# A hybrid decoder layer on eight cores: the order of the first transfers and the first two key tiles

## The chip, the cores and the metric

One Trainium2 chip, eight cores. The program runs on all eight at once, each core works on 64 of the 512 tokens, and no core talks to another. Time is device time in microseconds of the slowest core. Three runs of the kernel before gave 362.07, 362.29 and 363.26 us, median 362.29 us.

## The reference

One post-norm decoder layer in float32, 512 tokens, width 1024. Its first sub-layer is what the change touches:

```python
proj = x @ w_in
qkv, z, a, b, q_n, kv6, g_n, gate_a, gate_b = jnp.split(proj, split_pts, axis=-1)
qkv = jax.nn.silu(causal_dwconv(qkv, conv_w))
...
g = -jnp.exp(a_log) * jax.nn.softplus(a + dt_bias)
beta = jax.nn.sigmoid(b)
o_a = gated_delta_rule(qg, kg, vg, g, beta)
...
o_b = nsa_attention(q_n, kv6, g_n, positions, ...)
y = jax.nn.sigmoid(gate_a) * (o_a @ w_up_gdn) + jax.nn.sigmoid(gate_b) * (o_b @ w_up_nsa)
x = layer_norm(DN_ALPHA * x + y @ w_mix_out, ln1_g, ln1_b)
```

After it come cross-attention into 256 memory tokens and a SwiGLU feed-forward part of width 2816, each with its own layer norm. Keys and values of the first sub-layer are needed for all 512 tokens on each core, everything else for the core's own 64.

## The kernel before, in words

**Window tiles.** Keys, values and the six projections of the sparse attention are 14 tiles of 128 output columns (four key heads, four value heads, six others) over a window of 512 tokens. x comes transposed as `xraw`, eight chunks of 128 input channels by 512 tokens. For accuracy each float is split in two parts that TensorE takes at full rate: `xh` and `xl` of x, `whi` and `wlo` of a tile's weights. ScalarE writes the high part by a copy with rounding, VectorE (for x and tiles 0 and 1) or GpSimd (later tiles) subtracts it from the original for the low part. A tile is then eight chunks times three products (lines 472 to 474) into bank n mod 2, in `window_tile`. Its result is copied out by ScalarE in `tile_out`: key and value tiles go to `pads`, from where VectorE runs the causal convolution (`conv`, lines 1252 to 1264). `tile_out(n)` also makes the high part of tile n + 2.

**Buffers.** `pads` and `xraw` share memory, so VectorE zeroes the pads (line 1234) only when TensorE has read `xraw` for the last time, in the second of the two `window_gates`. These multiply x with the 20 small columns (a, b and the sparse attention's gates) into bank 2. `whi` and `wlo` hold two tiles each.

**Transfers.** SyncE issues all transfers of the opening in one queue, in the order of its program (lines 369 to 382): half of the first weights load (a load is 1 MB, two tiles), the gate weights, x in three parts (chunks 0 and 1, 2 to 4, 5 to 7), the second half, then small inputs (113 vectors, the positions copied to all partitions, a_log, dt_bias), the second weights load, a table of constants, the core's own columns of x, and the stream of weights. Weights pass through 18 slots of 8 KB a partition; a load into a used slot waits until what it held is read. Every engine runs its own program in order, and semaphores join them; the order of work is written out by hand.

**TensorE's order.** Eight products on zeros, tile 0 with the first gates amid it, the second gates, tiles 1 and 2, a transposition of the 113 vectors, tiles 3 and 4, and so on with own projections between. In VectorE's order the sines and cosines of the positions (lines 1240 to 1250) and the convolutions stand behind the zeroing of the pads; they need the table, the positions and the vectors.

**The last stage.** The down projection (line 952) is 88 products over eleven loads `ffn_down`, then a layer norm and the store.

The lines that the prediction speaks of:

```python
1232             dve.wait_ge(x_lo, KD)
1233             dve.wait_ge(abg_t, 1)
1234             dve.memset(pads[:, :, 0:16], 0.0).then_inc(pads_zero, 1)
```

## Time and profile before

| | |
|---|---|
| median of three runs | 362.29 us |
| profiled execution | 363.83 us |
| span of its slowest core (3) | 362.1 us |
| spans of all cores | 352.1 to 362.1 us |
| busy on core 3: TensorE products, VectorE, ScalarE, GpSimd | 330.3, 163.5, 111.6, 40.6 us |
| DMA | 94.51 MB, 261 GB/s in the mean |

The busy share in tenths, the granted clock and the transfers in 40 slices of 9.05 us:

```profile
PE   6396999999999999999999999899999899998673
DVE  0341999998583395868789631300230300010003
PEclk9569999999999999999999999999999999999999
DMA  6819984455639283895608299999999999999990
GB/s 101 258 72 291 353 355 176 152 199 226 220 138 363 98 345 120 252 409 185 232 13 347 83 318 319 324 335 346 339 342 342 346 322 322 307 343 347 351 418 33
```

A digit is the busy share of a slice in tenths, 9 is 90% or more; PEclk is the clock that TensorE was granted, in tenths of 2.4 GHz. A core's span runs from its first to its last instruction; the execution's own time is 1.7 us longer than the longest span. In the rows further down a time is counted from the start of the span.

### The profile page before, as it was taken

Reading aid. Unit: us, or ns where it says so; the run is one execution under the profiler, and the core shown is the slowest. Engines: PE = TensorE matmul, PEld = TensorE weight load, DVE = VectorE, ACT = ScalarE, POOL = GpSimd, SP = SyncE. Lnnn points to the kernel's source line nnn. Section 1 sums busy time; section 2 is a strip of 40 time slices with the busy share of each in tenths; the row PEclk is TensorE's granted clock in tenths of the full one; section 3 lists DMA queues with packets and bytes.
Section 4 is the critical chain, followed back from the end, with each engine's and each line's share of the span. In section 5 each row is a group of like instructions: output and inputs, shape, how many; then the busy total and the mean of one; then the engine's idle time right before and its main releaser. Section 6 shows DMA issues by size and latency. Waiting matters only on the chain.

```text
span 362.1 us, 4932 instructions; the slowest of 8 cores (352.1 to 362.1 us)
## 1 busy us (share of the span) xinstructions
PE 330.3 (91%) x2053; PEld 201.5 (56%) x2053; DVE 163.5 (45%) x337; ACT 111.6 (31%) x205; POOL 40.6 (11%) x30
## 2 busy tenths in 40 slices
PE   6396999999999999999999999899999899998673
PEld 5255867666666775777689863335784333333120
DVE  0341999998583395868789631300230300010003
ACT  2323352745564302765144130114303200013000
POOL 0003432222222221211010000000000000000000
PEclk9569999999999999999999999999999999999999
DMA  6819984455639283895608299999999999999990
GB/s 101 258 72 291 353 355 176 152 199 226 220 138 363 98 345 120 252 409 185 232 13 347 83 318 319 324 335 346 339 342 342 346 322 322 307 343 347 351 418 33
DMA packets 15656, 94.51 MB, mean 261 GB/s; under 512 B 2913, under 2 KB 3538, under 8 KB 5522
## 3 DMA queue, kind: packets, MB, share of 16 engines
q1 hardware_dynamic: 14978, 90.27, 72.7%
q0 software_dynamic: 656, 3.93, 3.0%
q8 instruction: 16, 0.26, 0.3%
q14 instruction: 6, 0.05, 0.0%
HBM read 93.93 MB, written 0.26 MB: 260 GB/s over the span
## 4 chain that ended last, share of the span: by engine, by line
PE 67%; DMA 12%; DVE 9%; SPq 5%; ACT 3%; POOL 1%; issue 1%; DVEq 0%
PE banks L482 13%; DMA slot<-ffn_down 9%; PE banks L932 7%; PE banks L472 6%; PE banks L474 6%; PE banks L473 6%; DMA slot<-stream 3%; SPq L375 3%; PE banks L937 2%; PE banks L884 2%; PE banks L868 2%; PE banks L914 2%; PE banks L742 2%; DVE Xinv L1502 1%; POOL wlo L417 1%; PE banks L522 1%
## 5 line engine op out<-in xcount | busy, mean ns | idle before, releaser
L472 PE MATMUL banks<-xh,wlo 128*128 128x512 f32 x112 | 46.3, 414 | 9.9 <-DVE xl L1230 7.1
L473 PE MATMUL banks<-xl,whi 128*128 128x512 f32 x112 | 44.9, 401 | 0.0
L474 PE MATMUL banks<-xh,whi 128*128 128x512 f32 x112 | 44.9, 401 | 0.0
L417 POOL TENSOR_TENSOR wlo<-slot,whi 128x1024 fp32r<-128x1024 f32 x12 | 30.0, 2506 | 96.0 <-ACT whi L974 96.0
L472 PEld LDWEIGHTS banks<-xh,wlo 128*128 128x128 f32 x112 | 21.6, 193 | 19.2 <-issue 10.5
L932 PE MATMUL banks<-slot,xnT 128*64 128x512 f32 x128 | 28.9, 593 | 0.1
L952 PE MATMUL banks<-slot,hT 128*64 128x512 f32 x88 | 20.8, 601 | 6.7 <-DMA slot<-ffn_down 6.7
L1563 DVE BATCH_NORM_STATS2 small<-banks 128x6 f32<-128x512 f32 x3 | 2.1, 699 | 51.4 <-PE banks L952 29.0
L1259 DVE SCALAR_TENSOR_TENSOR kvT<-pads,vecT,kvT 128x512 f32<-128x512 f32 x24 | 24.2, 1007 | 0.9
L474 PEld LDWEIGHTS banks<-xh,whi 128*128 128x128 f32 x112 | 21.7, 194 | 4.9
L473 PEld LDWEIGHTS banks<-xl,whi 128*128 128x128 f32 x112 | 21.8, 194 | 4.2
L482 PE MATMUL banks<-slot,xo 128*64 128x512 f32 x96 | 22.6, 602 | 0.0
L1603 DVE TENSOR_TENSOR hH<-silu_t,banks 128x512 f32<-128x512 f32 (+1 forms) x3 | 1.8, 639 | 37.9 <-PE banks L932 37.3
L932 PEld LDWEIGHTS banks<-slot,xnT 128*64 128x64 f32 x128 | 9.1, 137 | 16.5 <-issue 16.2
L952 PEld LDWEIGHTS banks<-slot,hT 128*64 128x64 f32 x88 | 5.6, 136 | 21.7 <-DMA slot<-ffn_down 14.0
L974 ACT ACTIVATE whi<-slot 128x1024 fp32r<-128x1024 f32 x14 | 14.7, 1050 | 9.3 <-DMA slot<-stream 9.3
L1165 ACT ACTIVATE small<-small,cst 128x1 f32<-128x1 f32 x3 | 0.9, 295 | 44.4 <-DVE small L1569 44.4
L482 PE MATMUL banks<-slot,yT 128*64 128x512 f32 x64 | 14.2, 595 | 0.2 <-ACT yT L1157 0.2
L985 ACT ACTIVATE nsaT<-banks 128x512 f32<-128x512 f32 x6 | 3.6, 594 | 31.7 <-PE banks L474 31.7
L1209 ACT ACTIVATE silu_t<-banks 128x512 f32<-128x512 f32 (+1 forms) x3 | 1.6, 560 | 35.3 <-PE banks L932 33.4
L482 PEld LDWEIGHTS banks<-slot,xo 128*64 128x64 f32 x96 | 6.1, 136 | 11.1 <-issue 11.0
L983 ACT ACTIVATE pads<-banks 128x512 f32<-128x512 f32 x8 | 4.7, 592 | 22.9 <-PE banks L474 16.2
(321 smaller groups left out, 543.1 us busy)
## 6 DMA issues: line engine op xcount, KB each, us to landing
slot<-stream SPq DMA_DIRECT2D x48, 1024.0 KB, 9.5
slot<-ffn_main SPq DMA_DIRECT2D x16, 1024.0 KB, 20.7
slot<-ffn_down SPq DMA_DIRECT2D x11, 1024.0 KB, 30.9
slot<-ffn_rest SPq DMA_DIRECT2D x8, 768.0 KB, 21.8
xraw<-xT SPq DMA_DIRECT2D x2, 768.0 KB, 14.7
...
```

The source lines that it names most:

```text
L375: sp.dma_start(posi[:, :], pos[0].partition_broadcast(P)).then_inc(small_loaded, 16)
L417: pool.tensor_tensor(wlo[:, n % 2, :], slots[at][:, (n % 2) * KD * P:(n % 2 + 1) * KD * P], whi[:, n % 2, :].bitcast(F32), ALU.subtract).t ...
L472: mm(ps, wlo[:, n % 2, c], xh[:, k, :], start=k == 0, stop=False)
L473: mm(ps, whi[:, n % 2, c], xl[:, k, :], start=False, stop=False)
L474: last = mm(ps, whi[:, n % 2, c], xh[:, k, :], start=False, stop=k == KD - 1)
L482: last = mm(pb[bank][head(hf, T), :], lhsT(2 * i + k), w[:, 1024 * k + 512 * hf:1024 * k + 512 * hf + 512], start=i == first and k == 0, s ...
L742: last = mm(to, a, even(Xinv[:, h, chunk(c)], l), start=True, stop=True)
L868: last = mm(pb[4 + g][:, 0:ML], qkT[:, k, 2 * g:2 * g + 2, :].rearrange("p h t -> p (h t)"), mT[:, k, :], start=k == 0, stop=k == KD - 1)
L932: last = mm(pb[FF_BANK[i][b]][head(hf, T), :], x, w[:, 1024 * b + 512 * hf:1024 * b + 512 * hf + 512], start=k == 0, stop=k == KD - 1)
L952: last = mm(pb[7][head(hf, T), :], hT[:, j, f, :], w[:, 1024 * f + 512 * hf:1024 * f + 512 * hf + 512], start=False, stop=j == JF - 1 and ...
L974: act.activation(whi[:, n % 2, :], slots[SLOT[at]][:, (n % 2) * KD * P:(n % 2 + 1) * KD * P], ACT.Copy).then_inc(w_hi, 1)
L1259: ins = dve.scalar_tensor_tensor(out=kvT[:, n, :], in0=pads[:, n % 4, 13 + tap:13 + tap + S], scalar=vecT[:, c:c + 1], in1=kvT[:, n, :], o ...
```

## The change

It does five things.

1. The 113 vectors (convolution taps, position embeddings, norm weight), a_log and dt_bias are columns of the constant table, already laid out by partition. Their transfers, the transposition of the vectors and its copy are gone. The table has 2194 columns, before 2073.
2. The core's own 67 columns of x are copied on chip by GpSimd out of `xraw`, once all of x has landed, and no longer transferred.
3. x comes in four parts (chunks 0 and 1, 2 to 4, 5 and 6, 7). The second half of the first weights load comes right behind the first part, the gate weights behind the second, and the second weights load ahead of positions and table.
4. Tiles 0 and 1 are worked together, by groups of chunks (two, two, then one at a time), both gates follow them, and tile 2 has buffers of its own (`whi_2`, `wlo_2`), its low part being made by VectorE.
5. TensorE opens with 17 products on zeros.

```diff
-C_END = C_GROUPS + 20
+C_VEC, C_DTB, C_ALOG = C_GROUPS + 20, C_GROUPS + 20 + 113, C_GROUPS + 20 + 117
+C_END = C_ALOG + 4
...
-X_PARTS = (0, 2, 5, 8)
+X_PARTS = (0, 2, 5, 7, 8)
...
+        whi_2 = reg("whi_2", [P, KD * P], AT + 48 + 28 + 32, F32R)
+        wlo_2 = reg("wlo_2", [P, KD * P], AT + 48 + 28 + 36, F32R)
...
+        def w_buffers(n):
+            return (whi_2[:, :], wlo_2[:, :]) if n == 2 else (whi[:, n % 2, :], wlo[:, n % 2, :])
...
             sp.dma_start(slots[0][:, 0:D], stream[0][:, 0:D]).then_inc(first_loaded, 16)
+            def x_part(n):
+                sp.dma_start(xraw[:, X_PARTS[n]:X_PARTS[n + 1], :], xT[:, X_PARTS[n]:X_PARTS[n + 1], :]).then_inc(x_loaded[n], 16)
+
+            x_part(0)
+            sp.dma_start(slots[0][:, D:2 * D], stream[0][:, D:2 * D]).then_inc(slot_loaded[0], 16)
+            x_part(1)
             sp.dma_start(abg_w[:, :, :], w_abg).then_inc(abg_loaded, 16)
-            for n in range(3):
-                sp.dma_start(xraw[:, X_PARTS[n]:X_PARTS[n + 1], :], xT[:, X_PARTS[n]:X_PARTS[n + 1], :]).then_inc(x_loaded[n], 16)
-            sp.dma_start(slots[0][:, D:2 * D], stream[0][:, D:2 * D]).then_inc(slot_loaded[0], 16)
-            sp.dma_start(vec[:, :], vecs).then_inc(small_loaded, 16)
-            sp.dma_start(posi[:, :], pos[0].partition_broadcast(P)).then_inc(small_loaded, 16)
-            sp.dma_start(alog, a_log[0].partition_broadcast(P)).then_inc(small_loaded, 16)
-            sp.dma_start(dtb, dt_bias[0].partition_broadcast(P)).then_inc(small_loaded, 16)
+            x_part(2)
+            x_part(3)
             load(1)
+            sp.dma_start(posi[:, :], pos[0].partition_broadcast(P)).then_inc(pos_loaded, 16)
             sp.dma_start(cst[:, :], table).then_inc(cst_loaded, 16)
-            sp.dma_start(xo[:, :, :], xT[:, :, OWN - GDN_CONV + 1:S]).then_inc(own_loaded, 16)
+            load(2)
             sp.dma_start(w2s[:, :, :], w2).then_inc(own_loaded, 16)
-            loads(("win", 2), ("gb", 3))
+            loads(("q", 0), ("gb", 3))
...
-            for n in range(2, N_WIN):
+            for part_of_x in range(4):
+                pool.wait_ge(x_loaded[part_of_x], 16)
+            pool.tensor_copy(xo[:, :, :], xraw[:, :, OWN - GDN_CONV + 1:S]).then_inc(own_cut, 1)
+            for n in range(3, N_WIN):
                 pool.wait_ge(w_hi, n + 1)
-                if n == 2:
-                    pool.wait_ge(w_lo, 2)
+                if n == 3:
+                    pool.wait_ge(w_lo, 3)
...
+            def window_step(n, k):
+
+                (hi, lo), c, ps = w_buffers(n), chunk(k), pb[n % 2]
+                mm(ps, lo[:, c], xh[:, k, :], start=k == 0, stop=False)
+                mm(ps, hi[:, c], xl[:, k, :], start=False, stop=False)
+                last = mm(ps, hi[:, c], xh[:, k, :], start=False, stop=k == KD - 1)
+                if k == KD - 1:
+                    last.then_inc(win_ps, 1)
+
+            def first_tiles():
+
+
+                for first, end in ((0, 2), (2, 4), (4, 5), (5, 6), (6, 7), (7, 8)):
+                    pe.wait_ge(x_lo, end)
+                    for n in range(2):
+                        if first == 0:
+                            pe.wait_ge(w_lo, n + 1)
+                        for k in range(first, end):
+                            window_step(n, k)
+
             def window_tile(n):
 
                 pe.wait_ge(w_lo, n + 1)
-                if n >= 2:
-                    pe.wait_ge(win_out, n - 1)
+                pe.wait_ge(win_out, n - 1)
                 for k in range(KD):
-                    if n == 0:
-                        if k == X_PARTS[2]:
-                            window_gates(0)
-                        pe.wait_ge(x_lo, k + 1)
-                    c, ps = chunk(k), pb[n % 2]
-                    mm(ps, wlo[:, n % 2, c], xh[:, k, :], start=k == 0, stop=False)
-                    mm(ps, whi[:, n % 2, c], xl[:, k, :], start=False, stop=False)
-                    last = mm(ps, whi[:, n % 2, c], xh[:, k, :], start=False, stop=k == KD - 1)
-                last.then_inc(win_ps, 1)
+                    window_step(n, k)
...
-            for _ in range(8):
+            for _ in range(17):
                 mm(pb[7][:, 0:256], zeros[:, 0:P], zeros[:, :], start=True, stop=True)
-            window_tile(0)
+            first_tiles()
+            window_gates(0)
             window_gates(1).then_inc(abg_t, 1)
-            window_tile(1)
             window_tile(2)
-            pe.wait_ge(cst_loaded, 16)
-            pe.wait_ge(small_loaded, SMALL)
-            turn(pb[3][:, 0:113], vec[:, :], ident[0:113, 0:113]).then_inc(vec_ps, 1)
             window_tile(3)
             window_tile(4)
-            pe.wait_ge(own_loaded, 32)
+            pe.wait_ge(own_cut, 1)
             own_load("q", 0)
             pe.wait_ge(abg_tcopied, 1)
-            pe.wait_ge(vec_done, 1)
+            pe.wait_ge(cst_loaded, 16)
...
-                w_high(n + 2)
+                if n:
+                    w_high(n + 2)
 
             w_high(0)
             for k in range(KD):
+                if k == X_PARTS[1]:
+                    w_high(1)
                 act.wait_ge(x_loaded[sum(k >= first for first in X_PARTS[1:])], 16)
                 act.activation(xh[:, k, :], xraw[:, k, :], ACT.Copy).then_inc(x_hi, 1)
-            w_high(1)
+            w_high(2)
+            tile_out(0)
+            tile_out(1)
             act.wait_ge(abg_t, 1)
-            tile_out(0)
             act.activation(abgT[:, :], pb[2], ACT.Copy).then_inc(abg_tcopied, 1)
-            tile_out(1)
             tile_out(2)
-            act.wait_ge(vec_ps, 1)
-            act.activation(vecT[:, :], pb[3][:, 0:113], ACT.Copy).then_inc(vec_done, 1)
             act.wait_ge(cst_loaded, 16)
             act.activation(ones_r[:, :], ones, ACT.Copy).then_inc(ones_done, 1)
...
             def w_low(n):
                 dve.wait_ge(w_hi, n + 1)
-                dve.tensor_tensor(wlo[:, n, :], slots[0][:, n * D:(n + 1) * D], whi[:, n, :].bitcast(F32),
+                hi, lo = w_buffers(n)
+                dve.tensor_tensor(lo, slots[SLOT[PLACE["win", n // 2]]][:, (n % 2) * D:(n % 2 + 1) * D], hi.bitcast(F32),
                                   ALU.subtract).then_inc(w_lo, 1)
 
             w_low(0)
             for k in range(KD):
+                if k == X_PARTS[1]:
+                    w_low(1)
                 dve.wait_ge(x_hi, k + 1)
                 dve.tensor_tensor(xl[:, k, :], xraw[:, k, :], xh[:, k, :].bitcast(F32), ALU.subtract).then_inc(x_lo, 1)
-            w_low(1)
+            w_low(2)
             dve.wait_ge(x_lo, KD)
             dve.wait_ge(abg_t, 1)
+            dve.wait_ge(own_cut, 1)
             dve.memset(pads[:, :, 0:16], 0.0).then_inc(pads_zero, 1)
 
 
-            dve.wait_ge(small_loaded, SMALL)
+            dve.wait_ge(pos_loaded, 16)
...
-            dve.wait_ge(vec_done, 1)
             conv(0)
...
-def constant_table(core):
+def constant_table(core, vecs, dt_bias, a_log):
 
     t = np.zeros((P, C_END), np.float32)
+    t[:, C_VEC:C_VEC + 113] = vecs.T
+    t[:, C_DTB:C_DTB + 4], t[:, C_ALOG:C_ALOG + 4] = dt_bias, a_log
```

SyncE's queue from its first transfer on, before (`slot_143` is the first slot, `slot_144` the second):

```order
L369 DMA slot_143<-stream 128x1024
L370 DMA abg_w<-w_abg 128x256
L372 DMA xraw<-xT 128x1024
L372 DMA xraw<-xT 128x1536 x2
L373 DMA slot_143<-stream 128x1024
L374 DMA vec<-vecs 113x128
L375 DMA posi<-pos 128x512
L376 DMA small<-a_log 128x4
L377 DMA small<-dt_bias 128x4
L363 DMA slot_144<-stream 128x2048
L379 DMA cst<-table 128x2073
L380 DMA xo<-xT 128x8x67
L381 DMA w2s<-w 128x256
L363 DMA slot_145<-stream 128x2048
```

and now:

```order
L373 DMA slot_143<-stream 128x1024
L375 DMA xraw<-xT 128x1024
L378 DMA slot_143<-stream 128x1024
L375 DMA xraw<-xT 128x1536
L380 DMA abg_w<-w_abg 128x256
L375 DMA xraw<-xT 128x1024
L375 DMA xraw<-xT 128x512
L367 DMA slot_144<-stream 128x2048
L384 DMA posi<-pos 128x512
L385 DMA cst<-table 128x2194
L367 DMA slot_145<-stream 128x2048
L387 DMA w2s<-w 128x256
L367 DMA slot_146<-stream 128x2048
```

The second half of the first load moved from fifth to third place, the second load from tenth to eighth, ahead of positions and table; vectors, a_log, dt_bias and own columns left the queue.

ScalarE from its first high part on, before (`whi` high parts of weights, `xh` of x, `pads` copies of finished tiles):

```order
L974 ACTIVATE whi<-slot_143 128x1024
L991 ACTIVATE xh<-xraw 128x512 x8
L974 ACTIVATE whi<-slot_143 128x1024
L983 ACTIVATE pads<-banks 128x512
L974 ACTIVATE whi<-slot_144 128x1024
L995 ACTIVATE abgT<-banks 128x512
L983 ACTIVATE pads<-banks 128x512
L974 ACTIVATE whi<-slot_144 128x1024
```

and now:

```order
L991 ACTIVATE whi<-slot_143 128x1024
L1011 ACTIVATE xh<-xraw 128x512 x2
L991 ACTIVATE whi<-slot_143 128x1024
L1011 ACTIVATE xh<-xraw 128x512 x6
L991 ACTIVATE whi_58<-slot_144 128x1024
L1000 ACTIVATE pads<-banks 128x512 x2
L991 ACTIVATE whi<-slot_144 128x1024
L1016 ACTIVATE abgT<-banks 128x512
L1000 ACTIVATE pads<-banks 128x512
```

Three high parts of weights are made before the first tile is copied out, and the two first tiles are copied out one after the other.

TensorE around the gates (`abg_w`), before, where tile 0 goes on behind the first four:

```order
L473 MATMUL banks<-xl,whi 128x512
L474 MATMUL banks<-xh,whi 128x512
L472 MATMUL banks<-xh,wlo 128x512
L473 MATMUL banks<-xl,whi 128x512
L474 MATMUL banks<-xh,whi 128x512
L458 MATMUL banks<-xraw,abg_w 32x512 x4
L472 MATMUL banks<-xh,wlo 128x512
L473 MATMUL banks<-xl,whi 128x512
```

and now, with all eight products of the gates between the end of tiles 0 and 1 and the start of tile 2:

```order
L474 MATMUL banks<-xl,whi 128x512
L475 MATMUL banks<-xh,whi 128x512
L473 MATMUL banks<-xh,wlo 128x512
L474 MATMUL banks<-xl,whi 128x512
L475 MATMUL banks<-xh,whi 128x512
L467 MATMUL banks<-xraw,abg_w 32x512 x8
L473 MATMUL banks<-xh,wlo_59 128x512
L474 MATMUL banks<-xl,whi_58 128x512
```

Before, tile 1 stood between the last gate product and tile 2; now nothing does.

## Rows read from the trace of the kernel before

**Rows 1.** Spans and clocks of cores 1 to 3.

```profile
core 1: 357.4 us, clock 0.988
core 2: 352.1 us, clock 0.998
core 3: 362.1 us, clock 0.980
```

**Rows 2.** Chain of waits, core 3, 0 to 36 us (start, length, what).

```profile
7.85 9.05 SPq L375
...
19.68 12.11 DMA slot<-stream
...
31.80 1.07 ACT whi L974
...
32.95 2.36 POOL wlo L417
```

**Rows 3.** Timeline of TensorE, core 3 (start, length, line, out<-in, idle before).

```profile
1.26 6.31 PE L576 MATMUL banks<-zeros 128*128 128x256 f32 x16 [1.26 <-DVE zeros L1220]
14.19 0.76 PE L472 MATMUL banks<-xh,wlo 128*128 128x512 f32 x1 [6.62 <-DVE xl L1230]
...
25.88 1.07 PE L458 MATMUL banks<-xraw,abg_w 128*32 128x512 f32 x8
26.88 0.50 PE L472 MATMUL banks<-xh,wlo 128*128 128x512 f32 x1
...
32.23 0.39 PE L474 MATMUL banks<-xh,whi 128*128 128x512 f32 x1
35.35 0.50 PE L472 MATMUL banks<-xh,wlo 128*128 128x512 f32 x1 [2.73 <-POOL wlo L417]
```

**Rows 4.** Timeline of TensorE, core 2: first product, and first of its third tile.

```profile
10.65 0.47 PE L472 MATMUL banks<-xh,wlo 128*128 128x512 f32 x1 [3.51 <-DVE xl L1230]
...
25.31 0.39 PE L472 MATMUL banks<-xh,wlo 128*128 128x512 f32 x1
```

**Rows 5.** Windows: busy by engine, PEclk, DMA share, GB/s; core 3, then core 2.

```profile
2.00:17.00 15.00, 8.38 (x22) 5.91 (x20) 2.65 (x4) 3.29 (x7) 0.00 (x0) 0.76 0.89 208
17.00:26.00 9.00, 8.47 (x31) 4.75 (x34) 4.80 (x7) 3.49 (x6) 0.00 (x0) 0.63 0.15 53
...
17.00:26.00 9.00, 9.00 (x44) 6.47 (x43) 4.50 (x7) 2.61 (x5) 2.40 (x1) 1.00 1.00 385
```

**Rows 6.** Timeline of ScalarE, core 3.

```profile
16.20 3.48 ACT L991 ACTIVATE xh<-xraw 128x512 fp32r<-128x512 f32 x6 [2.37 <-DMA xraw<-xT]
19.59 1.04 ACT L974 ACTIVATE whi<-slot 128x1024 fp32r<-128x1024 f32 x1
27.37 0.60 ACT L983 ACTIVATE pads<-banks 128x512 f32<-128x512 f32 x1 [6.73 <-DVE pads L1234]
```

**Rows 7.** Timeline of VectorE, core 3; then VectorE and TensorE of core 1.

```profile
16.87 3.71 DVE L1230 TENSOR_TENSOR xl<-xraw,xh 128x512 fp32r<-128x512 f32 x6 [2.22 <-ACT xh L991]
...
27.13 0.11 DVE L1234 MEMSET pads<- 128x64 f32 x1 [5.24 <-PE banks L458]
34.78 0.80 DVE L1240 CAST rope_t<-posi 128x512 f32<-128x512 int32 x1 [7.54 <-DMA cst<-table]
...
28.12 0.43 DVE L1240 CAST rope_t<-posi 128x512 f32<-128x512 int32 x1 [5.17 <-DMA cst<-table]
...
28.20 0.50 PE L472 MATMUL banks<-xh,wlo 128*128 128x512 f32 x1
```

**Rows 8.** Windows and products of the down projection, core 3, then core 1.

```profile
315.00:345.00 30.00, 25.55 (x127) 8.86 (x125) 1.84 (x3) 4.64 (x8) 0.00 (x0) 1.00 1.00 350
...
L952 PE MATMUL banks<-slot,hT x88: 592/592/644, 328.6 to 355.6; 128*64 128x512 f32 x88
...
315.00:345.00 30.00, 22.06 (x104) 6.84 (x101) 1.84 (x3) 4.64 (x8) 0.00 (x0) 1.00 1.00 335
...
L952 PE MATMUL banks<-slot,hT x88: 592/592/643, 321.5 to 350.8; 128*64 128x512 f32 x88
```

39 lines of the change are left out of this document (17 added, 22 removed).

## The prediction

> **What bounds the kernel now.** I read the list of cores first, then the chain of waits of the slowest core up to its third tile, then the same stretch on other cores. The cores differ by 10 us though their programs are alike: core 2 spans 352.1 us, core 3 362.1 us [rows 1]. The difference is there before the third key tile begins and stays: core 3 starts that tile at 35.35 us [rows 3], core 2 at 25.31 us [rows 4], which is 10.04 us apart, and their spans are 10.0 us apart. So whatever moves the third tile on the latest core moves the end almost one for one, and the question is what the latest core waits for there.
>
> The chain of core 3 answers it [rows 2]: SyncE's queue is held for 9.05 us in the issue of the positions, the second load of window weights is issued at 19.68 us and arrives 12.11 us later, then ScalarE makes its high part and GpSimd its low part (1.07 and 2.36 us), and TensorE begins at 35.35 us after 2.73 us of idling [rows 3]. The windows show why a load of 1.05 MB takes so long: from 2 to 17 us the DMA engines moved 208 GB/s, from 17 to 26 us only 53 GB/s at a busy share of 0.15 [rows 5]. x and the first weights are in by about 19 us (ScalarE takes the later parts of x from 16.20 us and the second half of the first load at 19.59 us, right behind them [rows 6]); behind them stand the transfers of 16 bytes to a partition (a_log, dt_bias) and the positions, and the large load stands behind those. Core 2 moved 385 GB/s in the same 9 us, so the hole is not the same on all cores; it is deep on the slow one.
>
> A second thing on core 3 is the clock: TensorE ended the products on zeros at 7.57 us, idled 6.62 us, and started at 14.19 us [rows 3]; in the stretch of 2 to 17 us the mean granted clock was 0.76 and in 17 to 26 us 0.63 [rows 5], that is, part of it at the lower level of 1.2 GHz.
>
> **The change, part by part, on core 3.** All sums are made on its own execution: span 362.1 us, 363.83 us with what lies around it. The median of the three runs shown is 362.29 us, 1.54 us under that.
>
> *Transfers.* Removed: vectors, a_log, dt_bias and the 1024 short pieces of x's own columns. The table grows by 121 columns, 62 KB. Where I turn bytes into time I take 300 GB/s, between the 208 of the opening and the 350 and 385 seen later [rows 5, 8]; the table then costs 0.2 us more. In bytes, the second part of x now has 2.25 MB up to its end instead of 1.88 MB (half a weights load comes ahead of it, the gate weights go behind the first part). The 0.375 MB cost 1.25 us, but part 1 lands a little sooner without the gate weights; I take 17.2 us in place of 16.20. All of x and both halves of the first load end as before at 19 to 20 us. The second load (1.05 MB) is then next in the queue instead of behind the small ones: 3.5 us more, landed by 23 us instead of 31.8. With 1.07 us on ScalarE and at most the 2.36 us of GpSimd on VectorE [rows 2] the third tile's weights are ready by 26.4 us. The 12.11 us of transfer thus leave the path with 4 us to spare, and what is late next is TensorE itself.
>
> *The first two tiles by chunks.* TensorE can't go on past chunks 0 and 1 before chunks 2 and 3 are split: 17.2 us + two ScalarE copies of 0.58 us (six take 3.48 [rows 6]) + one subtraction of 0.62 us (six take 3.71 [rows 7]) = 19.0 us. 36 of the 48 products are left then, 0.23 us each at the upper clock (24 from 26.88 to 32.2 us [rows 3]), 8.3 us: 27.3 us. The later parts of x keep ahead of that (landed by 20 us). The eight gate products take 1.0 us for four at the upper clock [rows 3], 2.0 us, and 0.1 us of issue: 29.4 us. In before one tile still followed the gates; now none does, and this exposes a wait that was covered: the pads are zeroed only after the gates, the first tile's copy-out waits for that, and the third tile's bank waits for the copy-out. Its price is in the rows: gates end at 26.95, the memset runs at 27.13 [rows 7], the copy-out from 27.37 to 27.97 [rows 6], so 1.15 us with the semaphore. Third tile: 30.55 us. Queued behind that memset on VectorE is the whole rope and convolution work; it is not needed sooner than TensorE's tiles.
>
> *17 opening products instead of 8.* The first eight end at 7.57 us. Sixteen instructions stand for eight products, 0.43 us apart at the lower and half of that at the upper level, so 18 more take 3.9 us if the clock stays up, 7.7 us at most: the zeros end at about 11.3 us. x's first split chunk comes at about 13.9 us on this core, so they delay nothing there; on a core where it is ready at 10.65 us [rows 4] they delay a start that isn't on the path of the slowest. They shorten the idle stretch from 6.6 to 2.6 us, so the clock should mostly stay at 2.4 GHz; it may still fall, as the chunks come with gaps of 1 to 2 us. In 3 us at 1.2 GHz 1.5 us of work are lost. I charge 0.6 us for it (0 to 2.2). Third tile at 31.2 us, 4.2 us sooner than before.
>
> *Own columns by GpSimd.* 536 elements a partition. The nearest row is GpSimd's subtraction of 1024 elements in 2.36 us [rows 2]; between half of that and all of it, starting at 20 us, with VectorE's pads waiting for it at 29.4 us. It costs nothing; cover is 7 us.
>
> *Transposed vectors gone.* One small TensorE product and one small ScalarE copy, both between tiles: 0 to 0.3 us gained, I take 0.1. GpSimd no longer makes the third tile's low part, VectorE does in a time when it was idle: nothing.
>
> *Table and positions.* These now come behind the second weights load. VectorE's rope needs them at 29.5 us. 5.5 MB are to be in by then; 3.13 MB at 19.5 us and 2.4 MB at 300 GB/s give 27.5 us. Covered by 2 us. And a start level with the third tile is harmless: core 1's VectorE begins at 28.1 us with tile three at 28.20 us [rows 7], and that core needs the same time from there but for the last stage (below).
>
> *What comes back at the end.* From tile three on core 3 takes 362.1 - 35.35 = 326.8 us and core 1 357.4 - 28.20 = 329.2 us. The 2.4 us are the last stage, the down projection, where DMA is the bound: 27.0 us from first to last product on core 3, 29.3 us on core 1, with 350 GB/s against 335 GB/s [rows 8]. Core 3 is 10 us behind its neighbour, core 2; core 1 is in the middle of the field [rows 1] and has no such lag that I know of. I read that as two neighbours drawing on one memory, and a late core having it to itself at its end. When the slow cores catch up they lose that. The same working with core 2's own landings (first split chunk 10.65 us, where core 3 has 14.19 [rows 3, 4]) puts its third tile at about 26.6 us, 1.3 us later than before; the two are then 4.6 us apart instead of 10, and I take 1.3 us of the 2.3 (bounds 0 and 2.5).
>
> The Trainium skill has the rule for this in "HBM Reference", Specifications (TRN2): two cores share a memory domain, one alone streams about 425 GB/s, both get about 358 GB/s each. By that page the eleven loads of 11.5 MB would take 27 us alone and 32 us shared, an estimate from its figures, and a core that catches up fully could lose up to 5 us here, not 2.3; the rows have both cores under 358 GB/s, so this core was never alone for long.
>
> **Sum.** 31.2 + 326.8 - 0.1 + 1.3 = 359.2 us span, 360.9 us with what lies around it, 2.9 us less than the 363.83 of this execution. In a run with a less late core (the median run, 1.5 us lower) the gain is smaller: core 3's third tile moves by 4.2 us and core 2's by -1.3 us, so the new lateness follows the old with a slope of about 0.45, and 1.5 us less lateness before is 0.7 us less gain. 362.29 - 2.2 = 360.1; rounded up for the unknown clock, **360.3 us**.
>
> **The rivals.**
> - *All of it is kept.* The clock never falls, the slowest core's third tile comes at 28.5 us and its last stage stays at 27 us: 28.5 + 326.8 + 0.6 = 355.9 us, 357.6 us with the 1.7 us around it. For it: the hole of 53 GB/s made the spread. Against it: core 3 was behind from the start (208 GB/s up to 17 us), which no edit touches.
> - *The clock stays low on the late core.* In before the means of 0.76 over 15 us and 0.63 over 9 us [rows 5] stand for 7.2 and 6.7 us at half the clock, about 10 to 23.7 us in one piece, though work began at 14.19. If it is so again, the 36 products do 11 in 19.0 to 23.6 us and 25 in 5.8 us: 29.4 us, with gates and copy-out 3.3 us the third tile at 32.7 us, 1.5 us over the forecast, with less to give back at the end 361.5 us. For it: gaps remain. Against: the idle stretch is 4 us shorter.
> - *The last stage takes it all back.* Cores in step, and the down projection takes 31 us on the slowest, 4.0 us more than core 3's 27.0 instead of my 1.3: 360.1 + 2.7 = 362.8 us. For it: all cores at 335 to 350 GB/s there, with DMA share 1.00 [rows 8]. Against: the rows show 2.3 us between a staggered and a close pair, and closer than core 1 there is little left to go. By the page above this case could go that far.
> - *Slower: the table comes late.* Place: VectorE's wait for positions and table. The issue of the positions held the queue 9.05 us before; now the table and the third weights load stand behind it. If the table again took until about 37 us, rope and convolutions would start 6 us after tile three and the key convolutions would hold the copies of later tiles. It decides from a start of VectorE later than 35 us (34.78 before [rows 7]); at 37 us the end is 2 us later than before, 364.5 us. Against: the 9 us of holding passed while x was landing, and now the second load is ahead of it to fill the engines.
>
> **How the numbers follow.** Forecast 0.50 (359.2 to 361.5), all kept 0.17, clock low 0.15, last stage 0.08, table late 0.10. A change under 0.3% (1.1 us) can't be told from none here, so faster is below 361.2 us. Faster: 0.47 of the forecast, 0.17, 0.06 of the clock case = 0.70. Slower (over 363.4): 0.08 of the last rival. Same: the rest, 0.22. The range of 8 in 10 runs from 357.6 us (most of "all kept") to 362.8 us (all of "clock low" and the last stage's).
>
> **What would show it.** Right: on every core the DMA engines busy without a hole between x and the table; third tile at 26 to 28 us on fast and 30 to 32 us on slow cores, after about 1.1 us of idling for the copy-out of pads; spread of the spans 5 us, not 10; down projection about 29 to 30 us on most cores. Wrong: third tile on some core after 33 us, or waiting for anything but the copy-out; VectorE's first rope operation waiting for the table past 33 us; a tail over 31 us.

## The result, and the profile after

The changed kernel takes **358.36 us** in the median of four times (357.47, 358.24, 358.48 and 369.94 us), the kernel before 362.35 us. In some executions of every kernel here, as in the one of 369.94 us, the granted clock of one die's cores is held down and the time is some per cent longer; such executions and cores are left out of the ratios and of everything that follows. The ratio is 0.9873, 95% interval 0.9848 to 0.9898. Two later comparisons gave 0.9945 (0.9902 to 0.9987) and 0.9912 (0.9876 to 0.9949). So the three put the gain at 0.6 to 1.3%, with intervals from 0.1 to 1.5%, about 3.3 us in their mean; the forecast was 2.0 us, to 360.3 us within 357.6 to 362.8. The direction and the range held, the size did not.

The profiled execution took 357.47 us, 6.4 us less than the one of before. First the list of cores, against [rows 1]:

```profile
core 0: 354.5 us, clock 0.998
core 1: 353.1 us, clock 0.999
...
core 6: 355.8 us, clock 0.997
```

The spread is 2.7 us where it was 10. The fastest cores did not get faster (352.1 before, 353.1 now): the late ones caught up. Four lines of the page in 40 slices, in the order of those shown of before:

```profile
PE   8989999999999999898999998999998999998663
...
PEclk9999999999999999999999999999999999999998
DMA  7999654667397696985448699999999999999980
GB/s 154 360 350 338 216 187 135 221 162 233 117 286 267 174 284 174 293 290 188 168 127 288 210 295 340 351 341 340 337 337 345 350 323 337 324 354 343 341 286 31
```

The first three slices moved 154, 360 and 350 GB/s; before it was 101, 258 and 72. The hole is gone, and so are the 5 and 6 in the clock. SyncE's queue on core 6, timeline with start and length:

```profile
4.30 1.77 SPq L375 DMA_DIRECT2D xraw<-xT  x2
6.11 0.73 SPq L367 DMA_DIRECT2D slot<-stream  x1
6.89 0.59 SPq L384 DMA_DIRECT2D posi<-pos  x1
7.52 0.61 SPq L385 DMA_DIRECT2D cst<-table  x1
```

The second weights load is issued at 6.11 us (19.68 before), and the issue of the positions takes 0.59 us where it took 9.05 [rows 2]. TensorE of core 6, the slowest, against [rows 3]; the bracket is the idle time ahead:

```profile
1.27 9.63 PE L596 MATMUL banks<-zeros 128*128 128x256 f32 x34 [1.27 <-DVE zeros L1237]
11.34 0.50 PE L473 MATMUL banks<-xh,wlo 128*128 128x512 f32 x1 [0.44 <-DVE xl L1250]
...
14.78 0.51 PE L473 MATMUL banks<-xh,wlo 128*128 128x512 f32 x1 [0.15 <-DVE xl L1250]
...
23.17 1.92 PE L467 MATMUL banks<-xraw,abg_w 128*32 128x512 f32 x16
...
26.22 0.47 PE L473 MATMUL banks<-xh,wlo 128*128 128x512 f32 x1 [1.13 <-ACT pads L1000]
```

ScalarE of the same core, against [rows 6]:

```profile
12.76 1.68 ACT L1011 ACTIVATE xh<-xraw 128x512 fp32r<-128x512 f32 x3 [1.10 <-DMA xraw<-xT]
...
18.76 1.06 ACT L991 ACTIVATE whi<-slot 128x1024 fp32r<-128x1024 f32 x1 [1.43 <-DMA slot<-stream]
25.48 1.09 ACT L1000 ACTIVATE pads<-banks 128x512 f32<-128x512 f32 x2 [5.66 <-DVE pads L1255]
```

The third tile starts at 26.22 us here and at 25.5 to 26.7 us on all cores; before it was 25.3 to 35.35. What it waits for at the last is the copy-out of the first tile, 1.13 us. Its weights were in by 18.76 us. The windows of this core, against [rows 5] and [rows 8] (busy by engine, then the granted clock, DMA share, GB/s):

```profile
2.00:17.00 15.00, 14.40 (x56) 11.12 (x55) 6.32 (x9) 6.58 (x12) 0.58 (x1) 1.00 0.98 282
17.00:26.00 9.00, 8.09 (x44) 5.26 (x42) 3.57 (x7) 1.91 (x4) 0.50 (x1) 1.00 1.01 353
315.00:345.00 30.00, 22.07 (x101) 6.62 (x97) 1.84 (x3) 4.18 (x8) 0.00 (x0) 1.00 0.99 340
```

and the products of its down projection:

```profile
L969 PE MATMUL banks<-slot,hT x88: 592/592/644, 320.1 to 349.1; 128*64 128x512 f32 x88
```

The down projection takes 29.0 us from first to last product, 27.0 before on the slowest core [rows 8]: the slowest core's lateness is gone, and so is its shorter last stage.

### The profile page after: what moved, and what is told of

Read it like the earlier page. It is cut to its first block, busy times and chain, and to the rows that moved or that the text cites. A ratio compares the mean times of both kernels' runs of the same rounds, so it can differ in the third digit from the quotient of the medians.

```text
span 355.8 us, 4960 instructions; the slowest of 8 cores (353.1 to 355.8 us)
## 1 busy us (share of the span) xinstructions
PE 329.7 (93%) x2070; PEld 202.7 (57%) x2070; DVE 164.9 (46%) x338; ACT 111.7 (31%) x204; POOL 39.2 (11%) x30
## 4 chain that ended last, share of the span: by engine, by line
PE 72%; DMA 12%; DVE 10%; ACT 3%; issue 1%; POOL 1%; SPq 0%; DVEq 0%; ACTq 0%
PE banks L502 14%; DMA slot<-ffn_down 9%; PE banks L949 8%; PE banks L473 7%; PE banks L475 7%; PE banks L474 7%; DMA xraw<-xT 3%; PE banks L954 3%; PE banks L901 2%; PE banks L885 2%; PE banks L931 2%; PE banks L759 2%; DVE Xinv L1521 1%; PE banks L542 1%; PE banks L771 1%
## 5 line engine op out<-in xcount | busy, mean ns | idle before, releaser
L473 PE MATMUL banks<-xh,wlo 128*128 128x512 f32 x112 | 44.8, 400 | 1.7 <-ACT pads L1000 1.1
L475 PE MATMUL banks<-xh,whi 128*128 128x512 f32 x112 | 43.7, 390 | 0.0
L474 PE MATMUL banks<-xl,whi 128*128 128x512 f32 x112 | 43.7, 390 | 0.0
L426 POOL TENSOR_TENSOR wlo<-slot,whi 128x1024 fp32r<-128x1024 f32 x11 | 27.5, 2499 | 72.2 <-ACT whi L991 72.2
L949 PE MATMUL banks<-slot,xnT 128*64 128x512 f32 x128 | 28.9, 593 | 0.1
L1582 DVE BATCH_NORM_STATS2 small<-banks 128x6 f32<-128x512 f32 x3 | 2.1, 700 | 53.5 <-PE banks L969 31.1
L1280 DVE SCALAR_TENSOR_TENSOR kvT<-pads,cst,kvT 128x512 f32<-128x512 f32 x24 | 26.0, 1084 | 0.9
L502 PE MATMUL banks<-slot,xo 128*64 128x512 f32 x96 | 22.6, 602 | 0.0
L991 ACT ACTIVATE whi<-slot 128x1024 fp32r<-128x1024 f32 x14 | 14.7, 1052 | 6.5 <-DMA slot<-stream 6.3
L1226 ACT ACTIVATE silu_t<-banks 128x512 f32<-128x512 f32 (+1 forms) x3 | 1.6, 560 | 35.3 <-PE banks L949 33.4
L954 PE MATMUL banks<-slot,xnT 128*64 128x384 f32 x64 | 11.7, 486 | 0.0
## 6 DMA issues: line engine op xcount, KB each, us to landing
cst<-table SPq DMA_DIRECT2D x1, 1097.0 KB, 16.2
```

Source lines behind the costliest of these rows:

```text
L426: pool.tensor_tensor(wlo[:, n % 2, :], slots[at][:, (n % 2) * KD * P:(n % 2 + 1) * KD * P], whi[:, n % 2, :].bitcast(F32), ALU.subtract).t ...
L473: mm(ps, lo[:, c], xh[:, k, :], start=k == 0, stop=False)
L474: mm(ps, hi[:, c], xl[:, k, :], start=False, stop=False)
L475: last = mm(ps, hi[:, c], xh[:, k, :], start=False, stop=k == KD - 1)
L502: last = mm(pb[bank][head(hf, T), :], lhsT(2 * i + k), w[:, 1024 * k + 512 * hf:1024 * k + 512 * hf + 512], start=i == first and k == 0, s ...
L949: last = mm(pb[FF_BANK[i][b]][head(hf, T), :], x, w[:, 1024 * b + 512 * hf:1024 * b + 512 * hf + 512], start=k == 0, stop=k == KD - 1)
```

## The experiments

"Latest" is the latest of the cores in the profiled execution. The ratio is to the kernel before, measured on the same chip; "time" is the median. Two more kernels have a single time each and stand in the text alone.

| kernel | time, us | ratio (95%) | third tile, latest |
|---|---|---|---|
| before | 360.4 beside the kernels marked 1, 361.3 to 361.7 beside the others | 1 | 35.3 |
| before, 17 zero products (1) | 360.5 | 0.9997 (0.996 to 1.0035) | 31.1 |
| before, gate weights later | 361.9 | 1.0009 (0.9988 to 1.003) | 31.4 |
| before, small inputs in the table | 360.0 | 0.9959 (0.9941 to 0.9978) | 28.8 |
| the same, positions later | 360.0 | 0.9943 (0.9924 to 0.9962) | 28.6 |
| the same, 17 zero products too | 359.0 | 0.9922 (0.9895 to 0.9949) | 28.7 |
| changed (three comparisons) | 357.9, 358.3, 359.0 | 0.9873, 0.9945, 0.9912 | 26.7, 27.4, 27.5 |
| changed, 8 zero products | 359.8 | 0.9943 (0.9921 to 0.9965) | 28.9 |
| changed, four small transfers ahead (1) | 360.3 | 0.9969 (0.9933 to 1.0005) | 29.6 |
| changed, positions ahead | 358.6 | 0.9923 (0.9896 to 0.9949) | 26.5 |
| changed, tiles in turn | 359.3 | 0.995 (0.9914 to 0.9986) | 28.2 |
| changed, gates early | 359.1 | 0.9933 (0.9904 to 0.9962) | 26.4 |
| changed, table in two pieces | 358.1 | 0.9901 (0.9869 to 0.9933) | 27.1 |
| both of these | 357.9, then 356.8 | 0.9894, then 0.9873 (0.9819 to 0.9927) | 26.3, 26.7 |

**What made the hole.** First all four small transfers were put back ahead of the second load of the changed kernel (their contents come from the table; VectorE's rope waits for them to land, and nothing uses them):

```diff
+            sp.dma_start(vec[:, :], table[0:113, 0:P]).then_inc(extra_loaded, 16)
+            sp.dma_start(posi[:, :], pos[0].partition_broadcast(P)).then_inc(pos_loaded, 16)
+            sp.dma_start(sm(0, 4), table[0, C_ALOG:C_ALOG + 4].partition_broadcast(P)).then_inc(extra_loaded, 16)
+            sp.dma_start(sm(4, 4), table[0, C_DTB:C_DTB + 4].partition_broadcast(P)).then_inc(extra_loaded, 16)
             load(1)
-            sp.dma_start(posi[:, :], pos[0].partition_broadcast(P)).then_inc(pos_loaded, 16)
```

> The changed kernel with four transfers put back where they stood, ahead of the second weights load: 113 rows of 512 B, the positions, and two of 16 B to a partition (their bytes go to unused memory and VectorE's rope waits for them). Theory 'transfers': the hole of about 50 GB/s comes back at 17 to 26 us, the third tile on the slowest core waits for its weights until 28 to 31 us, 360 to 362 us. Theory 'clock': nothing, 358.4 us within 0.5.

Measured 360.3 us, a ratio of 0.9969 where the change had 0.991 in the mean: two thirds of the gain are gone, though the intervals just overlap. SyncE's queue of core 1, and its window of 17 to 26 us:

```profile
5.38 0.43 SPq L384 DMA_DIRECT2D vec<-table  x1
5.85 8.28 SPq L385 DMA_DIRECT2D posi<-pos  x1
14.17 0.43 SPq L386 DMA_DIRECT2D small<-table  x1
14.64 0.43 SPq L387 DMA_DIRECT2D small<-table  x1
15.12 0.43 SPq L368 DMA_DIRECT2D slot<-stream  x1
...
17.00:26.00 9.00, 7.52 (x42) 4.77 (x40) 0.12 (x1) 0.00 (x0) 0.00 (x0) 1.00 0.57 192
```

The hole is back, if not as deep: 192 GB/s, against 53 on the slowest core before and 353 in the changed kernel. The load issued at 15.12 us lands 11.26 us later and the third tile starts at 29.63 us, after 5.11 us of idling. Next, only the two transfers of 16 bytes to a partition were put back (the third and fourth added line above):

> The changed kernel with only the two transfers of 16 B to a partition put back ahead of the second weights load; positions stay behind it. If the 16 B transfers make the hole, it comes back nearly whole: the second load lands 4 to 7 us later, the third tile on the slowest core at 27 to 29 us, 358.5 to 361 us. If the positions made it, nothing: 358.4 us within 0.5. Theory 'clock': nothing.

The third tile was not late (25.0 to 26.8 us), so the 16-byte transfers alone do not make it late. They have a price, though: the second load landed at 18.4 to 22.6 us, 2.1 us later in the mean than in the changed kernel, and on three cores the table landed at 28.6 to 29.4 us, so that VectorE began its rope 2.3 to 4.1 us behind the third tile, and this cost them 3 to 5 us further on (see below). The one time is 359.67 us. Then only the positions went ahead of `load(1)`:

```diff
+            sp.dma_start(posi[:, :], pos[0].partition_broadcast(P)).then_inc(pos_loaded, 16)
             load(1)
-            sp.dma_start(posi[:, :], pos[0].partition_broadcast(P)).then_inc(pos_loaded, 16)
```

> The changed kernel with only the positions put back ahead of the second load of the weights. Theory 'every small transfer ahead of the weights gives its part' (three of them gone gave about 1.6 of 3.4 us, with the positions left ahead): the second part of whi lands at 22 us or later on some core, the third tile on the latest core between 27.5 and 29 us, and the time is 358.9 to 360.3. Rival 'the positions cost only behind the others, for their issue was held by a full queue': third tile at 25 to 27.4 us on all cores and the time that of the changed kernel, 358.0 to 358.7.

358.6 us, a ratio of 0.9923 that cannot be told from that of the changed kernel, and third tiles at 25.7 to 26.5 us: the rival held. The positions' issue took 0.52 to 1.17 us. From the other side, the kernel before with its small inputs in the table and the positions left where they were (the table's columns and `vecT`, `dtb`, `alog` as in the change):

```diff
-            sp.dma_start(vec[:, :], vecs).then_inc(small_loaded, 16)
             sp.dma_start(posi[:, :], pos[0].partition_broadcast(P)).then_inc(small_loaded, 16)
-            sp.dma_start(alog, a_log[0].partition_broadcast(P)).then_inc(small_loaded, 16)
-            sp.dma_start(dtb, dt_bias[0].partition_broadcast(P)).then_inc(small_loaded, 16)
             load(1)
```

> The kernel before with the vectors and the two 16-byte inputs taken into the table, so that three of the four small transfers ahead of the second load are gone with the transposition of the vectors; the positions stay ahead of it. Theory 'the transfers of a few bytes for each partition make the hole': the second part of whi lands at 23 us or sooner on every core, and the time is 358.8 to 360.5. Rival 'the positions make it' (their issue held the queue for 9.05 us before): second part of whi still at 25 us or later on the latest core, and 361 to 362.5. Rival 'each gives its part': in between, 360 to 361.5, and the issue of the positions about as long as before.

360.0 us, 1.6 us gained by this alone (0.8 to 2.1 by the interval; the transposition of the vectors on TensorE is gone with it). SyncE's queue of core 4, the one with the longest issue of the positions:

```profile
6.01 1.49 SPq L374 DMA_DIRECT2D posi<-pos  x1
7.54 1.02 SPq L363 DMA_DIRECT2D slot<-stream  x1
```

And the same with the positions behind `load(1)`:

```diff
-            sp.dma_start(posi[:, :], pos[0].partition_broadcast(P)).then_inc(small_loaded, 16)
             load(1)
+            sp.dma_start(posi[:, :], pos[0].partition_broadcast(P)).then_inc(small_loaded, 16)
```

> The kernel before with vectors and the two 16-byte inputs in the table, and now the positions moved behind the second load of the weights as well: nothing small is left ahead of it, the order of the tiles, the gate weights' place, the extra load of the own columns and the 8 zero products are as before. Theory 'every small transfer gives its part': the second part of whi at 22.5 us or sooner on every core, the third tile at 27.5 us or sooner, and the time is 358.4 to 359.6. Rival 'the positions cost nothing by themselves': as without this move, 359.6 to 360.4.

No difference: 360.0 us again. These clear the positions and point to the vectors' transfer. In the four kernels in which the vectors go ahead of the positions, the positions' issue held the queue for 6.30 to 9.05 us on all 32 cores; in the twelve kernels without the vectors' transfer it took 0.43 to 1.50 us on all 128 profiled cores, wherever it stood. The records of the packets say more: on core 3 of the kernel before the vectors' 113 packets start one behind the other, one every 0.024 us over 2.66 us from 19.0 us on, and each overlaps only its neighbours, by some nanoseconds, while many packets of the large transfers run side by side. That is how packets of a single DMA engine would look. The Trainium skill has the rule in "DMA: Bandwidth & Descriptors", Why a DMA increments its semaphore by 16 and not by 1: a transfer is spread over the largest number of engines up to 16 that divides its slowest dimension, so 128 partitions take 16 and, 113 being prime, these take one; the trace agrees. That the wait of the positions' issue is for room in that engine's queue is my reading; no run here had the vectors' transfer alone.

The hold is not the whole hole, however. On core 3 of the kernel before the second load was issued at 19.68 us, but its first packet moved at 26.08 us. From 21.29 to 28.03 us the 256 packets of the two 16-byte transfers went, 4 KB in 6.7 us, and the window of 22 to 26 us has almost nothing else:

```profile
22.00:26.00 4.00, 4.00 (x21) 1.73 (x17) 0.00 (x0) 0.00 (x0) 0.00 (x0) 0.80 0.03 2
```

That is a DMA share of 0.03 and 2 GB/s with a load of 1 MB waiting. On the 32 cores these packets took 2.3 to 7.6 us, and the load's first packet moved 1.1 to 6.4 us behind its issue. How the hole divides between the hold and these packets is not shown: no kernel had the vectors' transfer without the two small ones, and none had the positions and the small ones without the vectors.

**The opening.** In the kernel before, the second part of x landed at 16.2 us on the latest core; in the changed one at 13.3. The gate weights were suspected, which moved from ahead of x's second part to behind it. Put back in the changed kernel, then moved in the one before:

```diff
             sp.dma_start(slots[0][:, 0:D], stream[0][:, 0:D]).then_inc(first_loaded, 16)
+            sp.dma_start(abg_w[:, :, :], w_abg).then_inc(abg_loaded, 16)
...
             x_part(1)
-            sp.dma_start(abg_w[:, :, :], w_abg).then_inc(abg_loaded, 16)
```

> The changed kernel with the gate weights (128 KB in rows of 1 KB) back in second place in the queue, ahead of x, nothing else. Theory 'opening order' (a late core was late because this transfer stood in front of x): fewer bytes land by 12 us (2.1 instead of 2.6 MB), x's second part lands 1 to 3 us later on the latest core, third tile at up to 29 us, 359.5 to 361 us. Theory 'bytes only' (my prediction's working): 128 KB cost 0.4 us, 358.4 to 358.9 us.

```diff
-            sp.dma_start(abg_w[:, :, :], w_abg).then_inc(abg_loaded, 16)
             for n in range(3):
                 sp.dma_start(xraw[:, X_PARTS[n]:X_PARTS[n + 1], :], xT[:, X_PARTS[n]:X_PARTS[n + 1], :]).then_inc(x_loaded[n], 16)
+                if n == 1:
+                    sp.dma_start(abg_w[:, :, :], w_abg).then_inc(abg_loaded, 16)
```

> The kernel before with only the gate weights moved from ahead of x's second part to behind it. Theory 'the gate weights' place makes the late core's slow opening': the second part of x lands at 14.4 us or sooner on every core (16.2 on the latest before), the first product is never behind 14.5 us, and the time is 0.5 to 2 us under the kernel before, 359.5 to 361.5. Rival 'the opening is slow for reasons that belong to no transfer's place': the latest core's second part of x still at 16 us or later, time as before, 361 to 362.5. Rival 'only the bytes in between count', 164 KB at 350 GB/s: 0.5 us sooner on every core, and the hole behind it swallows it, time as before within 0.3.

In the first the second part of x landed at 15.5 us on one core, with its third tile at 29.0 us; its one time is 358.69 us. The second gave nothing at all (361.9 us), and a core at 15.1 us all the same. The theory fell. What stands is a count: of 48 cores in six kernels with the old order of the first five transfers (or with only the gate weights moved in it), four got the second part of x later than 15 us (15.0 to 16.2); in the kernels with the new order it was none of 104 (the latest at 14.6), and one of 8 with the gate weights put back. Why a core is slow there, and which of the order's parts cures it, stays open.

**The zeros.** One line differs here: in the kernel before, the other way round in the changed kernel, and in the kernel before with its small inputs in the table and the positions moved.

```diff
-            for _ in range(8):
+            for _ in range(17):
```

> The kernel before (362.35 us) with 17 opening products instead of 8 and nothing else. Theory 'transfers': late cores wait for the second load as before, so under 0.8 us gained, 361.6 to 362.4 us. Theory 'clock': most of the 4 us, 358.5 to 360 us.

> The changed kernel with 8 products on zeros, a second time, since the first gave no undisturbed time. Theory 'the longer bridge pays where no hole follows': 0.5 to 1 us above the changed kernel, 358.7 to 359.4, low clock for 7 us or more on the late cores against 3 to 6. Rival 'worth nothing anywhere': 358.1 to 358.6.

> The same with 17 products on zeros instead of 8. Theory 'the longer bridge pays only where no hole follows it' (in the kernel before it gave nothing): 0.5 to 1 us under the same kernel with 8, fewer us at the low clock on every core (3 to 6 instead of 8 to 12 on the late cores), the third tile at 27 us or sooner, 357.9 to 358.8, so that all but 0.5 us of the change's gain is there. Rival 'the bridge is worth nothing anywhere': no difference between the two, both within 0.3 us.

In the kernel before, 17 zeros give nothing (0.9997). TensorE of core 7, and its window of 17 to 26 us:

```profile
11.56 0.47 PE L472 MATMUL banks<-xh,wlo 128*128 128x512 f32 x1 [0.46 <-DVE xl L1230]
...
31.14 0.79 PE L472 MATMUL banks<-xh,wlo 128*128 128x512 f32 x1 [4.41 <-POOL wlo L417]
...
17.00:26.00 9.00, 9.00 (x47) 5.93 (x40) 1.95 (x4) 1.27 (x2) 0.00 (x0) 1.00 0.35 124
```

The clock is up, and the time so won is waited away, 4.41 us, for weights that come through the hole. With the hole gone nothing takes it back: 17 instead of 8 zeros are worth 1.0 us in the median (360.0 to 359.0, same chip), and 8 instead of 17 cost the changed kernel about 1 us (0.9943 against 0.991 in the mean). The intervals of these ratios overlap, but the cores show the same amount: from ScalarE's start on the second part of x to the third tile it takes 13.5 us in the mean with 17 zeros and 14.6 to 14.7 with 8, in both pairs of kernels. In the last of the three kernels the third tile of the latest core still came at 28.7 us, not by 27 as expected: x came late there, at 15.2 us. This is core 5 with 8 zeros and the rest of the change, its opening and its first window:

```profile
1.26 6.53 PE L596 MATMUL banks<-zeros 128*128 128x256 f32 x16 [1.26 <-DVE zeros L1237]
12.58 0.79 PE L473 MATMUL banks<-xh,wlo 128*128 128x512 f32 x1 [4.79 <-DVE xl L1250]
...
2.00:17.00 15.00, 10.21 (x26) 7.75 (x25) 6.25 (x8) 6.50 (x12) 0.49 (x1) 0.78 0.96 269
```

After 4.79 us of idling the engine starts at the lower level of 1.2 GHz (a product takes 0.79 us, not 0.50) and the window's mean clock is 0.78, not 1.00; over their whole span seven cores spent 8 to 14 us at that level, against 3 to 5 in the profile of the changed kernel. The same kernel had been run before:

> The changed kernel (358.4 us) with 8 opening products on zeros instead of 17. Theory 'transfers' (the small transfers ahead of the second weights load made the late cores late): TensorE starts at about 11 us as before, the clock may fall on some cores between 10 and 20 us, up to 1.5 us lost, 358.4 to 359.9 us. Theory 'clock' (the gain came from keeping the clock up): the kernel loses most of its gain, 361 to 362 us.

It has no time of its own here; on the two cores that count the third tile started at 27.2 and 26.6 us, against 26.2 and 26.4.

**The order of the first tiles.** Tiles 0 and 1 one after the other as before, the gates amid tile 0 and behind it, all else as changed:

```diff
-                for first, end in ((0, 2), (2, 4), (4, 5), (5, 6), (6, 7), (7, 8)):
-                    pe.wait_ge(x_lo, end)
...
+                pe.wait_ge(w_lo, 1)
+                for k in range(KD):
+                    if k == 5:
+                        window_gates(0)
+                    pe.wait_ge(x_lo, k + 1)
+                    window_step(0, k)
+                window_gates(1).then_inc(abg_t, 1)
+                pe.wait_ge(w_lo, 2)
+                for k in range(KD):
+                    window_step(1, k)
...
-            window_gates(0)
-            window_gates(1).then_inc(abg_t, 1)
```

> The changed kernel with tiles 0 and 1 in the old order: tile 0 chunk by chunk with the first gates amid it, second gates, then tile 1 whole. Theory 'chunks matter': tile 1's 5.5 us all come after the last part of x, third tile 1 to 2 us later, 359.5 to 360.5 us. Rival: the order by chunks only exchanges one wait for another, since the copy-out of tile 0 (1.1 us) is hidden behind tile 1 again: 358.4 us within 0.6.

359.3 us against 358.3 on that chip, with intervals that overlap widely; and with 8 zeros the kernel before with small inputs and positions moved has the same ratio as the changed one, 0.9943 both. So working by chunks is worth 0 to 1 us. The next kernel keeps the chunks and puts the gates ahead of the last one, so that the copy-out's wait of 1.13 us is covered again:

```diff
+                    if first == 7:
+                        window_gates(0)
+                        window_gates(1).then_inc(abg_t, 1)
...
-            window_gates(0)
-            window_gates(1).then_inc(abg_t, 1)
```

> The changed kernel with the eight gate products ahead of the last chunk (12 products less 6, that is six products or 1.4 us) of tiles 0 and 1 instead of behind it, so that the pads are zeroed while TensorE still works. Theory: the wait of 1.1 us before the third tile shrinks to about 0.2 us, every core 0.9 us earlier, 357.4 to 357.8 us. Rival: the gates then wait for the last part of x and the copy-out still ends late, nothing, 358.4 us.

The third tile came sooner, at 23.8 to 26.4 us, but the time was 359.1 us. One core had its table 2.3 us behind the third tile and fell 6 us behind the others, from 67 us on. That made a late table the next thing to test.

**A late table.** The control, run beside the two above, and the changed kernel once more:

> The changed kernel itself, on the chip of these runs, as the control for the three others. Every theory: about 358.4 us, third tile at 25.5 to 27 us on all cores.

> The changed kernel once more, as the level on one chip beside the next one: 358.0 to 358.8 and 3 to 4 us under the kernel before. If it comes out above 359, the price of the shorter bridge (a_8zeros_b) and of the chunk order were read against too low a level.

The latter's profile has the case by itself. Core 4's rope starts 0.77 us behind its third tile, core 3's 0.90 us ahead of it; their third tiles start at 25.81 and 25.80 us. Core 4, its TensorE, VectorE and GpSimd, and the window behind:

```profile
67.54 0.77 PE L561 MATMUL banks<-sq_l,ones_r 128*128 128x512 f32 x1 [2.49 <-issue]
...
64.56 2.73 DVE L1320 TENSOR_TENSOR sq_l<-sq_f,sq_h 128x512 fp32r<-128x512 f32 x1
...
64.17 2.58 POOL L426 TENSOR_TENSOR wlo<-slot,whi 128x1024 fp32r<-128x1024 f32 x1 [4.86 <-ACT whi L991]
...
66.00:72.00 6.00, 4.46 (x13) 3.60 (x14) 5.83 (x8) 1.49 (x3) 0.74 (x1) 0.72 0.85 302
```

and core 3:

```profile
64.86 0.40 PE L561 MATMUL banks<-sq_l,ones_r 128*128 128x512 f32 x1
...
62.64 0.69 DVE L1320 TENSOR_TENSOR sq_l<-sq_f,sq_h 128x512 fp32r<-128x512 f32 x1
...
63.76 4.36 DVE L1280 SCALAR_TENSOR_TENSOR kvT<-pads,cst,kvT 128x512 f32<-128x512 f32 x3
...
64.14 2.64 POOL L426 TENSOR_TENSOR wlo<-slot,whi 128x1024 fp32r<-128x1024 f32 x1 [6.76 <-ACT whi L991]
...
66.00:72.00 6.00, 6.00 (x28) 4.24 (x28) 5.12 (x7) 2.37 (x5) 0.79 (x1) 1.00 0.54 172
```

A VectorE instruction that meets GpSimd's subtraction stands until that has ended: `sq_l` takes 2.73 instead of 0.69 us on core 4, and three convolution steps take 4.36 instead of 2.33 us on core 3. Nobody waits for the convolution; TensorE waits for `sq_l`, 2.49 us (its row names no releaser, but `sq_l` ends at 67.29 us and the product starts at 67.54). From 67.3 us on its clock is down, 0.72 in the mean of 66 to 72 us. Core 4 begins the down projection 297.3 us behind its third tile, core 3 293.2 us: 4.2 us more, of which 1.7 are left for the clock.

In the changed kernel and those made from it, without the vectors' transfer, no such wait shows on the 80 cores whose rope began at most 0.58 us behind the third tile, and they begin the down projection 293.0 to 294.6 us behind it; on the six with 0.77 to 4.14 us TensorE waits 2.5 to 2.9 us there and begins it 295.9 to 299.4 us behind. On four of the six the clock fell after the wait, on two it did not. The rope's start is not all that decides: with the four small transfers put back, cores at 0.70 and 0.91 us had no such wait, and one at 1.02 us had. The Trainium skill's page "SBUF — State Buffer", Who interferes with whom, has the rule: an instruction of VectorE with two inputs in SBUF and one of GpSimd that reads SBUF exclude each other, and the later one stands still until the first is through; the trace agrees, with the numbers above.

The remedy is to send the columns that the rope and the convolutions need ahead of the second load, and the rest behind the third (the waits for the two pieces are not shown):

```diff
             x_part(3)
+            sp.dma_start(cst[:, C_ALPHA:C_END], table[:, C_ALPHA:C_END]).then_inc(near_loaded, 16)
             load(1)
             sp.dma_start(posi[:, :], pos[0].partition_broadcast(P)).then_inc(pos_loaded, 16)
-            sp.dma_start(cst[:, :], table).then_inc(cst_loaded, 16)
             load(2)
+            sp.dma_start(cst[:, 0:C_ALPHA], table[:, 0:C_ALPHA]).then_inc(cst_loaded, 16)
```

> The changed kernel with its table sent in two pieces: the last 274 columns (the rope's constants and the vectors, 140 KB on the core) directly behind x and ahead of the second load of the weights, the other columns behind the third load as before. Theory 'late table is a cliff': the rope is to start within 0.6 us of the third tile's first product on every core, the wait of about 2.8 us at the key norm's product at 65 to 69 us is to appear on none, and since it appeared on few cores of the changed kernel, the time is 357.8 to 358.4, never above 359 in an undisturbed run. The rows of 1096 bytes ahead of the weights cost 140 KB at 350 GB/s, 0.4 us. Rival 'anything small ahead of the second load opens the hole again', as the four small transfers did: the second part of whi is to land at 24 us or later on one or more cores, the third tile at 28 us or later, and the time is 359.5 to 361.

358.1 us, all four runs between 357.65 and 358.27; the rope began 0.90 us ahead of the third tile on all eight cores. With the early gates added:

> The table in two pieces as in a_split, and eight gate products ahead of the last chunk's products. Theory 'late table is a cliff': with the gates early the third tile starts at 24 to 26.4 us, 1 us sooner than in the changed kernel, and now the table is there too, so nothing waits at the key norm and the 1 us is kept: 356.8 to 357.6. Rival 'what is gained at the opening is given back in the down projection' (all cores share the memory there): the third tile 1 us sooner, the end the same, 358.0 to 358.6. Rival 'the hole is back': third tile at 28 us or later on some core, 359.5 to 361.

> The table in two pieces and the gates early, a second time, beside the changed kernel on the same chip. Theory 'the 1 us at the third tile is kept but for what the shared memory takes back at the end': 357.4 to 358.1, 0.3 to 0.8 us under the changed kernel, no undisturbed run above 359. Rival 'all is given back': equal to the changed kernel within 0.2 us in the median, and only the runs at 359.5 to 361 are gone.

357.9 us of four times and 356.8 us of three, against 359.0 us of seven for the changed kernel beside the latter (356.56 to 359.86). None of its own seven times was above 358.80 us. It leads the changed kernel by 0.4 and by 2.1 us; the intervals of the ratios overlap, so its lead in the median is likely and not shown. The wait at the key norm is absent from its 16 profiled cores, as from the 8 of the kernel before it; in the changed kernel only 2 of 20 cores had it, so that alone might be chance. What the remedy does show is the rope 0.9 to 1.5 us ahead of the third tile on all 24.

## Why the prediction was right in its direction and wrong in its size

- **The hole and the second load: right in what goes, half right in who made it.** The load was to land by 23 us; its high part is made from 18.76 us. The prediction put the hole down to the 16-byte transfers and the positions standing ahead. The positions cost nothing measurable. The 16-byte transfers have their part, up to 6.4 us between the load's issue and its first packet. What the prediction did not see is the vectors' transfer, which held the queue for 6.30 to 9.05 us wherever it stood.
- **The second part of x at 17.2 us: this step failed.** It took the late core's slow opening as given ("which no edit touches"), though the order of the first five transfers was edited. Measured were 12.8 us on the slowest core, at most 14.0 in three profiles of the changed kernel. On the profiled pair this term is most of what made the forecast gain too small; why x comes sooner on the latest core stays open.
- **From there to the third tile: right but for the clock.** From x to the third split chunk 2.0 us (forecast 1.8), the 36 products 14.78 to 23.08 us, 8.3 (8.3), gates 2.0 with issue (2.1), copy-out 1.13 (1.15). The charge for the clock, 0.6 us, was not due: its mean was 1.00 in both windows. So the third tile came at 26.2, not 31.2 us: 4.4 of the 5.0 us are x, 0.6 the clock.
- **The zeros: right that they hold the clock up, wrong to take their worth from the idle stretch alone.** What they are worth depends on what is waited for behind them: nothing ahead of a hole, 1 us without one.
- **What comes back at the end: right in kind.** From third tile to end 329.6 us, forecast 326.8 - 0.1 + 1.3 = 328.0. The down projection took 27.6 to 29.0 us on the eight cores, a little under the 29 to 30 forecast for most; that neighbours drawing on one memory are the cause was not tested. The sum then stands as 359.2 - 5.0 + 1.6 = 355.8 us, the measured span.
- **The scaling to the median run: failed too.** A slope of 0.45 was taken from two cores of one execution, with the late core's opening held fixed. The gain of the profiled pair was 6.4 us and that of the medians 4.0, then 3.0 and 2.6 us in the later comparisons, where 2.9 and 2.2 were forecast.
- **The rivals.** "All of it is kept" came nearest: third tiles at 25.5 to 26.7 us, even under its 28.5, but with the last stage giving back. That its span of 355.9 us meets the measured 355.8 is luck: the third tile came 2.3 us sooner than it said and the rest took 2.2 us longer. "The table comes late" had the right place and the wrong threshold and price: the rope's start was not decisive beyond 35 us but, on six cores, from 0.77 us behind the third tile on, at 3 to 6 us each. The claim that a start level with the third tile is harmless held. Whether late tables are why one comparison gave 1.3% and another 0.6% is not shown: the profiles of these two have no such wait, only that of the third has it.

Worked out by parts, between kernels of one chip: small inputs in the table 1.6 us, the place of the positions 0, the 17 zeros behind these 1.0 us, all the rest (chunk order, gate weights, own columns, the third tile's buffers) 0 to 1 us.
